# Order of the value products of a head pair in two attention stages: by head, or by key block

**Profiler page.** The page is one execution under the profiler, slowest core; times in us unless marked ns, Lnnn a source line. Parts: engine busy times, 40 slices in busy tenths (PEclk is TensorE's granted clock), DMA queues, the critical chain, the costliest instruction groups (busy, mean ns, idle before and its releaser), DMA issues. The chain is left out here.

```text
span 3216.0 us, 50647 instructions
## 1 busy us (share of the span) xinstructions
PE 2960.7 (92%) x17564; PEld 2479.8 (77%) x17564; DVE 1705.5 (53%) x2736; ACT 1230.3 (38%) x2040; POOL 315.2 (10%) x287
## 2 busy tenths in 40 slices
PE   6799998998989998999988899997995699999999
PEld 2588886754578887888865599985994499999999
DVE  0433327856343333333256465586699966555555
ACT  1322223345232223322234454455452344444443
POOL 0100003200010001000021000000285500000000
PEclk8799999999899999999998899999998999999999
DMA  7422221257122222322323445531461055555554
GB/s 282 163 98 98 98 98 66 79 185 267 53 79 98 98 98 72 107 96 97 104 79 134 147 156 182 205 134 66 170 223 46 0 178 205 182 181 182 182 182 143
DMA packets 125240, 426.97 MB, mean 133 GB/s; under 512 B 13912, under 2 KB 25304, under 8 KB 124640
## 3 DMA queue, kind: packets, MB, share of 16 engines
q1 hardware_dynamic: 112896, 409.51, 36.3%
q10 hardware_dynamic: 12256, 16.29, 1.4%
HBM read 419.45 MB, written 6.29 MB: 132 GB/s over the span
## 5 line engine op out<-in xcount | busy, mean ns | idle before, releaser
L1367 PE MATMUL bank<-H,w_hi 128*128 128x256 f32 (+1 forms) x3232 | 1087.7, 337 | 59.7 <-DVE H L841 58.4
L818 DVE TENSOR_TENSOR w_lo<-raw,w_hi 128x1024 fp32r<-128x1024 f32 x588 | 719.8, 1225 | 756.9 <-ACT w_hi L430 748.0
L1368 PE MATMUL bank<-H,w_hi 128*128 128x256 f32 (+1 forms) x3232 | 1067.9, 330 | 0.0
L1369 PE MATMUL bank<-H,w_lo 128*128 128x256 f32 (+1 forms) x3232 | 1067.4, 330 | 0.0
L430 ACT ACTIVATE w_hi<-raw 128x1024 fp32r<-128x1024 f32 x628 | 660.0, 1052 | 237.5 <-PE bank L1369 209.5
L1367 PEld LDWEIGHTS bank<-H,w_hi 128*128 128x128 f32 x3232 | 623.2, 193 | 130.2 <-issue 69.9
L1368 PEld LDWEIGHTS bank<-H,w_hi 128*128 128x128 f32 x3232 | 623.3, 193 | 59.5 <-issue 5.6
L1369 PEld LDWEIGHTS bank<-H,w_lo 128*128 128x128 f32 x3232 | 622.5, 193 | 54.4
L1367 PE MATMUL bank<-pw_hi,w_hi 128*128 128x256 f32 x1024 | 290.2, 283 | 0.0
L1368 PE MATMUL bank<-pw_lo,w_hi 128*128 128x256 f32 x1024 | 289.8, 283 | 0.0
L1369 PE MATMUL bank<-pw_hi,w_lo 128*128 128x256 f32 x1024 | 289.8, 283 | 0.0
(11 more groups left out here) (200 smaller groups left out, 2798.2 us busy)
## 6 DMA issues: line engine op xcount, KB each, us to landing
raw<-w_stream_dram SPq DMA_DIRECT2D x772, 512.0 KB, 3.3
gelu_scratch<-gelu ACTq DMA_DIRECT2D x40, 128.0 KB, 2.7
gelu_in<-gelu_scratch ACTq DMA_DIRECT2D x40, 128.0 KB, 3.2
bias<-bias_in_dram ACTq DMA_DIRECT2D x1, 3072.0 KB
X<-x_in_dram SPq DMA_DIRECT2D x1, 2048.0 KB, 14.2
mem<-mem_in_dram SPq DMA_DIRECT2D x1, 1024.0 KB, 10.0
rope<-rope_in_dram ACTq DMA_DIRECT2D x2, 512.0 KB
sub<-sub_in_dram ACTq DMA_DIRECT2D x1, 1024.0 KB
```

Source lines behind the costliest of these rows:

```text
L818: nc.vector.tensor_tensor(w_lo[:, s, :], raw[:, s, :], w_hi[:, s, :].bitcast(F32), ALU.subtract).then_inc(lo_ready, 1)
L1367: nc.tensor.matmul(to, w_hi[:, s, cut], hi, start=first, stop=False, skip_group_check=True)
L1368: nc.tensor.matmul(to, w_hi[:, s, cut], lo, start=False, stop=False, skip_group_check=True)
L1369: return nc.tensor.matmul(to, w_lo[:, s, cut], hi, start=False, stop=last, skip_group_check=True)
```

**Starting point.**

| what | before |
| --- | --- |
| median of 3 runs | 3216.13 us (3212.57 to 3219.68) |
| profiled execution, own time | 3217.85 us |
| profiled execution, span | 3216.0 us |
| TensorE (PE) busy | 2960.7 us, 92% |
| VectorE (DVE) busy | 1705.5 us, 53% |
| ScalarE (ACT) busy | 1230.3 us, 38% |
| value products L1599, second attention | 128 matmuls, 1738.6 to 1833.9 us |
| value products L1599, third attention | 64 matmuls, 2166.6 to 2196.9 us |

**Computes.**

```python
# second attention (window_gqa)
p = jax.nn.softmax(jnp.concatenate([s_w, s_c, sink_b], axis=-1), axis=-1)
o = jnp.einsum('bnhgqk,bnkhd->bnqhgd', p_w, v_w) + jnp.einsum('bnhgqk,bkhd->bnqhgd', p_c, v_c)
# third attention, memory heads; dilated and block-sparse heads have the same form with a bias
p = jax.nn.softmax(s, axis=-1).astype(v.dtype)
return jnp.einsum('bhsm,bhmd->bhsd', p, v)
```

**Modification.** The loops over the two heads (`c`) and over the key blocks (`k`) change places. Operands, destinations, start and stop flags, waits and the number of instructions stay.

```diff
                         nk = 4 if pair == "pair_b" else 2
-                        for c in range(2):
-                            t = pT[:, p % 2, c * D:c * D + nk * NT].rearrange("p (k q) -> p k q", k=nk)
-                            for k in range(nk):
+                        for k in range(nk):
+                            for c in range(2):
+                                t = pT[:, p % 2, c * D:c * D + nk * NT].rearrange("p (k q) -> p k q", k=nk)
                                 at = (p // 2) * HEAD if pair == "pair_b" else (2 * p + c) * HEAD
                                 v = (V if pair == "pair_b" else Vc)[:, k, at:at + HEAD]
                                 ins = nc.tensor.matmul(to[HEAD * c:HEAD * (c + 1), 0:NT], v, t[:, k, :], start=k == 0,
                                                        stop=k == nk - 1)
```

**Forecast.** TensorE's own order was taken to set the pace in the second attention; 7.2 us saved there plus 0.4 us in the third made 7.6 us off 3216, so 3208.5 us, range 3201 to 3217 us.

**Effect.** The kernel needs nearly the same time, 0.34% less.

| what | before | after |
| --- | --- | --- |
| median of 8 runs each | 3215.95 us | 3205.14 us |
| ratio, 95% interval | | 0.9966 (0.9952 to 0.9980) |
| profiled execution, own time | 3217.85 us | 3203.28 us |
| profiled execution, span | 3216.0 us | 3201.4 us |
| TensorE busy | 2960.7 us | 2948.6 us |

The kernel is 0.34% faster, between 0.20 and 0.48%, which is 6.4 to 15.4 us. Each engine executes the same instructions; the order at L1599 alone differs.

The account below looks back on a forecast made before the run.

Parts of the forecast that it names:

- Different columns run side by side: Value products: neighbouring matmuls in different column groups run side by side, those in the same group one behind the other.
- The saving per pair: Second attention: sixteen value matmuls fall from about 2.75 to 1.85 us at full clock, saving 0.9 us a pair.
- a shorter block moves the whole loop: Second attention: TensorE's order sets the pace and VectorE's wait follows the scores, so eight pairs save 7.2 us.
- The cost of a matmul before: Second attention, old order: value matmuls of 256 columns take 172 ns each at full clock, read as same-group neighbours in sequence.
- The third attention: Eight value matmuls at 128 ns each are already near the floor; saving 0.05 us a pair, 0.4 us in all.
- The total: Whole kernel: 7.6 us saved, giving 3208.5 us; chance 0.58 of faster by over 0.2%.
- The way to slower, by the clock: Second attention: 1.2 GHz through value products and transposes adds 1.7 us a pair, 13.6 in all, 3229.7 us; slower's chance 0.05.

**Why the prediction held, and where it read the rows wrongly.**

The main cause: in the second attention, sixteen value matmuls of a head pair took 2.79 us at full clock when one head came first and the other behind it, and 1.87 us with the two heads in turn, because the heads use different halves of TensorE's columns, matmuls in different halves run side by side, and with one head first half of them had no partner within reach. That is 0.92 us for each of eight pairs, 7.4 us at full clock. The whole kernel went from 3215.95 to 3205.14 us, ratio 0.9966 (0.9952 to 0.9980).

**Different columns run side by side: right, and shown.** The prediction inferred it from the modulation product, which TensorE does between the pairs of this stage and which alternates four strips of columns. With the heads in turn but both in the same half of the columns, sixteen took 3.60 us; in the old order of heads, but with successive key blocks in different halves, they took 1.88 us. In every run the half of the columns and the half of the PSUM partitions that is written are one choice, so which of the two the neighbours share isn't told apart. The Trainium skill, page "TensorE: Matmul & The Clock Gate", section "Part 3: Packing small matmuls — row/col tiling", says that matmuls that fill only a part of the array can be placed in different tiles of it and then run concurrently, and that the start partition of the output is the column tile. The traces agree, with 3.60 us in one half against 1.87 in both.

**The saving per pair: the size was right, in part by luck.** Forecast were 1.85 us a block at full clock and 0.9 us saved; measured were 1.87 and 0.92. But the 1.85 came from 115 ns a matmul, a choice a little under what matmuls of other shapes took (125 to 129 ns with 512 and 128 columns), and not from the cost that the prediction named. Had its 172 ns been what neighbours in one half cost, two halves side by side would take 86 ns each, some 1.4 us a block.

**That a shorter block moves the whole loop: right.** The prediction had TensorE's own order set the pace: value products, transposes, modulation product, scores, and then VectorE's work on those scores, for which TensorE waits. That wait was 2.29 us before and is 2.29 us after, and the stage became 8.9 us shorter. In the other direction, with all value products in one half of the columns, blocks longer by 13.3 us in total made the two stages 13.4 us longer.

**The cost of a matmul before: the step that was misread.** The prediction took 172 ns, the mean over the block, for what neighbours in one half cost one behind the other. The runs give the parts. In one half alone, eight more matmuls cost 3.60 - 1.87 = 1.73 us, so 216 ns each; alternated, 1.87 - 1.01 = 0.86 us, so 107 ns each, half of it. Both leave about 0.15 us a block that isn't paid per matmul (3.60 - 16 x 0.216, and 1.87 - 16 x 0.107). One behind the other, sixteen are thus 3.60 us, and the kernel before took 2.79: it already hid 0.81 us, nearly four matmuls of 216 ns, at its one change from head to head. Its trace shows them: the second head's first matmul starts together with the first head's fifth, so the block is four matmuls alone, four pairs and four alone, 12 x 0.216 + 0.15 = 2.74 us, close to the 2.79 measured. The change makes it eight pairs.

**The third attention: right that nothing was to be had, wrong in the reason.** The prediction saw 128 ns each and took it for near a floor of 125 to 129 ns; but 1.02 us is about 0.15 us a block and 107 ns each. With four matmuls of the trace per head instead of eight, the one change of heads hides all of the second head's work: 1.87 us if both use the same half, 1.02 one head after the other, 1.01 in turn. Forecast were 0.4 us and the blocks gave 0.01 us each; with the second attention alone changed the kernel had a ratio of 0.9963 (0.9951 to 0.9976), no less than with both. That runs of four are harmless shows in the second attention too: two key blocks of one head, then two of the other, took 1.93 us.

**The total: low within its interval.** The sum was 7.6 us, and 10.8 were measured, with an interval of 6.4 to 15.4. The sum took all of a block's saving at full clock; the stage had a mean granted clock of 0.86 in both traces, and 7.4 us of work at full clock is 8.6 us there. What is left, 2 us, lies within the interval, and its cause stays open. The clock alone moves as much: with the same order of value products, the second attention took 86.8 us at a mean clock of 0.86 in the changed kernel, and 82.2 us at 0.92 where the third was left as before. Length times clock is steadier, 82.3 us before and 74.6 and 75.6 us in these two.

**The way to slower, by the clock: did not come about.** The prediction priced 13.6 us for value products and transposes both at 1.2 GHz. Single blocks did run mostly at that level (means of 0.56 and 0.61 in the changed kernel, 0.57 in the kernel before), and over all eight the mean fell from 0.89 to 0.76. But the rest of the stage had less of it, and the stage's mean was 0.86 before and after.

**What to carry to other kernels.**

When float32 matmuls use only half of the output columns, order them so that work for the other half is never far behind. It added no instruction here and took a block from 2.79 to 1.87 us; with all of it in one half it is 3.60. A change of half every four matmuls of the trace, two of the program, gave nearly all of it, so such short runs need no reordering. Before pricing such a change, look at the starts in short stretches of a block and not only at its mean: the mean of 172 ns was no cost of its own but a mixture of 216 ns alone and 107 ns in pairs. Compare blocks at one granted clock, and see where two spans differ ahead of the first changed instruction.

**What the runs showed of the hardware.**

TensorE starts matmuls for the other half of the columns well before a run in the first half is through. In the third attention, one head after the other, each matmul waits 216 ns for its predecessor in the same half. If the second head's could start only once the first head's last had started, at 3 x 0.216 = 0.65 us, the block would take 0.65 + 4 x 0.216 + 0.15 = 1.66 us; it took 1.02. The stretches of the kernel before show it directly: two matmuls have started 0.03 us into that block.

The Trainium skill, page "TensorE: Matmul & The Clock Gate", section "The mechanism", has matmuls starting and ending strictly in program order. For matmuls in different column groups that does not agree with the 1.02 us, and the measurement decides. How far ahead TensorE reaches is a number of matmuls here, and no time. In all eight blocks of the second attention, with eight matmuls of one head and then eight of the other, the second head's first starts together with the first head's fifth, past three that have not started. In a block at a granted clock of 1.00 that is 0.91 us after its start, and in one at 0.50 it is 1.76 us. In the third attention the second head's first again passes three, and starts at once. Whether it counts matmuls alone or the weight loads with them, and whether the limit of three holds for other shapes or types, was not tried.
